# Moving the dots of fetched U rows between the stages of a PEER layer, and fewer row operations per group of V slabs

### What does this kernel compute?

```python
def peer(xn, wq, subkeys, u_tab, v_tab):
    ...
    idx = jnp.take_along_axis(cidx, top_p, axis=-1)     # 8 heads x 16 experts of 16384 per token
    gate = jax.nn.softmax(top_v, axis=-1)
    ...
    def block(args):
        xb, ib, gb = args
        h = jnp.einsum('md,med->me', xb, u_tab[ib])
        return jnp.einsum('me,med->md', gb * jax.nn.gelu(h, approximate=False), v_tab[ib])
```

### Which lines change?

The 128 dots were divided as 48 beside the gates (one per batch), 32 in the U tail (two per slab) and 48 in V (twelve per eight slabs). They become 72 beside the gates (one in even batches, two in odd ones), 36 in the tail and 20 in V (ten per eight slabs). The 128 additions of V rows go from twelve to ten per eight slabs. GpSimd issues its gathers in the gates stage in the same pattern of one and two.

```diff
-DOT_TAIL = 32
-DOT_GATE = N_BATCH
+DOTS_TAIL = [2, 2, 2, 3, 3, 3, 3] + [2] * 9
+DOT_TAIL = sum(DOTS_TAIL)
+DOT_GATE = N_BATCH + N_BATCH // 2
 DOT_V = P - DOT_GATE - DOT_TAIL
-V_STEP = 12
+V_STEP = 10
 V_DOTS = DOT_V // V_STEP
 V_ADDS = P // V_STEP
...
                     last.then_inc(S["hot1_ready"], 1)
-                    gather(b + GR - 1)
-                for n in range(N_BATCH + GR - 1, N_GATH):
+                    for n in range(3 * b // 2, 3 * (b + 1) // 2):
+                        gather(n + GR - 1)
+                for n in range(DOT_GATE + GR - 1, N_GATH):
                     gather(n)
...
                             hot_rows(q * 8 + (b + 1), q * (2 * TG) + 8 * (b + 1), (b + 1) % 2)
-                        dot(q * 8 + b, b % GR)
+                        for n in range(3 * b // 2, 3 * (b + 1) // 2):
+                            dot(q * 12 + n, n % GR)
...
                 for x in range(len(SEQ) - P_TAIL):
                     split_lo(dve, S_WQ + P_TAIL + x + AHEAD)
-                    if x < DOT_TAIL // 2:
-                        dot(DOT_GATE + 2 * x, 2 * x % GR)
-                        dot(DOT_GATE + 2 * x + 1, (2 * x + 1) % GR)
+                    for n in range(DOT_GATE + sum(DOTS_TAIL[:x]), DOT_GATE + sum(DOTS_TAIL[:x + 1])):
+                        dot(n, n % GR)
...
-                def eight_values(it, odd, it2, final, work=(), per=0, base=0):
+                def eight_values(it, odd, it2, final, work=(), per=0, base=0, turn=0):
...
                         for c in range(per * r // 8, per * (r + 1) // 8):
-                            work(base + c, c % GR)
+                            work(base + c, (turn + c) % GR)
```

More of the change, by code:

```diff
@@ L87 @@
 REGION = 53200
-assert N_SLABS == S_WG + 8 and DOT_V == 48 and (S_WQ + P_GATE) % RING == 0
+assert N_SLABS == S_WG + 8 and DOT_V == 20 and (S_WQ + P_GATE) % RING == 0
 C_ID, C_ONE, C_TRI, C_CHUNK, C_NEGT, C_POSD, C_M16, C_M32, C_M64 = [P * i for i in range(9)]
@@ L2044, in _ @@
                         eight_values(i2 * 2 + odd, odd, i2, False, dot, V_STEP,
-                                     i2 * (2 * V_STEP) + (odd * V_STEP + DOT_GATE + DOT_TAIL))
+                                     i2 * (2 * V_STEP) + (odd * V_STEP + DOT_GATE + DOT_TAIL),
+                                     odd * V_STEP + DOT_GATE + DOT_TAIL)
                 dve.wait_ge(S["gath_used"], P)
@@ L2056, in _ @@
                         eight_values(i2 * 2 + odd, odd, i2, False, add_row, V_STEP,
-                                     i2 * (2 * V_STEP) + (odd * V_STEP - V_DOTS * V_STEP))
+                                     i2 * (2 * V_STEP) + (odd * V_STEP - V_DOTS * V_STEP), (odd - V_DOTS) * V_STEP)
                 for it in range(V_DOTS + V_ADDS, NKEYS // 8):
@@ L2060, in _ @@
                     eight_values(it, it % 2, it // 2, it == NKEYS // 8 - 1, add_row,
-                                 P - V_ADDS * V_STEP if first else 0, V_ADDS * V_STEP)
+                                 P - V_ADDS * V_STEP if first else 0, V_ADDS * V_STEP, V_ADDS * V_STEP)
                     if first:
```

### What does the profiler show before the change?

How to read it: one execution, slowest core, us unless ns; L and a number is a source line. 1 busy time by engine, 2 the same in 40 slices (tenths; PEclk the granted TensorE clock), 3 DMA queues, 4 the chain that set the end, 5 groups by cost and what they waited for, 6 DMA issues and landing times.

```text
span 3653.8 us, 60398 instructions
## 1 busy us (share of the span) xinstructions
PE 3480.2 (95%) x19938; PEld 3274.3 (90%) x19938; DVE 2780.2 (76%) x5756; ACT 1522.4 (42%) x2306; POOL 1285.0 (35%) x1052
## 2 busy tenths in 40 slices
PE   7999999999998999999989999999999989999997
PEld 5878799999998999999868777999999989999996
DVE  6257588888887888888572675888988878888884
ACT  4334433336764333333343444333467633333333
POOL 0000001218774456666000000121277744566640
PEclk9999999999999999999989999999999999999998
DMA  3200144458889999999232002444588899999981
GB/s 134 75 30 1 54 148 140 143 166 290 299 293 356 378 379 385 371 381 375 74 103 75 18 1 76 148 148 148 183 295 296 298 356 390 380 376 379 373 336 61
DMA packets 266272, 814.24 MB, mean 223 GB/s; under 512 B 24816, under 2 KB 106992, under 8 KB 262512
## 3 DMA queue, kind: packets, MB, share of 16 engines
q1 hardware_dynamic: 92592, 339.06, 26.0%
q0 software_dynamic: 73728, 268.47, 19.4%
q10 hardware_dynamic: 99776, 204.50, 15.5%
HBM read 709.17 MB, written 102.76 MB: 222 GB/s over the span
## 4 chain that ended last, share of the span: by engine, by line
PE 68%; DMA 14%; DVE 9%; issue 4%; POOL 3%; ACT 1%; DVEq 1%; SPq 0%; ACTq 0%; POOLq 0%; PEldq 0%
PE bank L389 18%; PE bank L390 18%; PE bank L391 18%; DMA gath<-slabs,rows_of 8%; DMA gath<-u_rows,rows_of 6%; PE bank L1385 5%; POOL gath L551 3%; PE bank L1148 2%; DVE acc L2028 1%; DVE wlo L386 1%; PE bank L436 1%; PE bank L412 1%; PE bank L1341 1%; DVE act_w L1989 1%; DVE w_lo L1994 1%
## 5 line engine op out<-in xcount | busy, mean ns | idle before, releaser
L386 DVE TENSOR_TENSOR wlo<-raw,whi 128x1024 fp32r<-128x1024 f32 x636 | 804.1, 1265 | 412.7 <-ACT whi L379 383.0
L389 PE MATMUL bank<-act_hi,whi 128*128 128x384 f32 (+1 forms) x2944 | 1052.0, 357 | 12.6 <-DVE act_lo L466 6.2
L390 PE MATMUL bank<-act_lo,whi 128*128 128x384 f32 (+1 forms) x2944 | 1039.3, 353 | 0.0
L391 PE MATMUL bank<-act_hi,wlo 128*128 128x384 f32 (+1 forms) x2944 | 1038.7, 353 | 0.0
L379 ACT ACTIVATE whi<-raw 128x1024 fp32r<-128x1024 f32 x636 | 674.5, 1061 | 542.9 <-PE bank L391 514.9
L389 PE MATMUL bank<-w_hi,whi 128*128 128x384 f32 x2048 | 697.0, 340 | 41.7 <-DVE w_lo L1994 41.7
L390 PE MATMUL bank<-w_lo,whi 128*128 128x384 f32 x2048 | 692.1, 338 | 0.0
L391 PE MATMUL bank<-w_hi,wlo 128*128 128x384 f32 x2048 | 691.8, 338 | 0.0
L543 POOL TENSOR_TENSOR onehot<-onehot,cidx 128x800 f32<-128x800 f32 x56 | 123.9, 2244 | 1509.3 <-DVEq L1879 1509.3
L389 PEld LDWEIGHTS bank<-act_hi,whi 128*128 128x128 f32 x2944 | 557.1, 189 | 54.2 <-issue 6.2
L551 POOL DMA_INDIRECT gath<-slabs,rows_of x256 | 499.4, 1951 | 277.8 <-DVE acc L2028 238.2
(11 more groups left out here) (306 smaller groups left out, 3804.9 us busy)
## 6 DMA issues: line engine op xcount, KB each, us to landing
raw<-slabs SPq DMA_DIRECT2D x636, 512.0 KB, 4.5
hidden_dram<-hst ACTq DMA_DIRECT2D x256, 192.0 KB, 3.3
gates_dram<-stage ACTq DMA_DIRECT2D x24, 2048.0 KB, 7.6
h_sb<-hidden_dram ACTq DMA_DIRECT2D x64, 768.0 KB, 8.3
g_sb<-gates_dram ACTq DMA_DIRECT2D x32, 1536.0 KB, 20.5
gath<-u_rows,rows_of POOLq DMA_INDIRECT x256, 8.0
gath<-slabs,rows_of POOLq DMA_INDIRECT x256, 8.6
res<-x_t SPq DMA_DIRECT2D x1, 2048.0 KB, 9.2
```

The costliest lines, as they stand in the source:

```text
L386: nc.vector.tensor_tensor(wlo[k][:], raw[k][:], whi[k][:].bitcast(F32), ALU.subtract).then_inc(s_slab_lo, 1)
L389: nc.tensor.matmul(out, a_hi, b_hi, start=first, stop=False)
L390: nc.tensor.matmul(out, a_hi, b_lo, start=False, stop=False)
L391: return nc.tensor.matmul(out, a_lo, b_hi, start=False, stop=last)
```

### What were the times without the change?

| | |
|---|---|
| runs | 3657.48, 3658.39, 3646.56 us |
| profiled execution, span | 3653.8 us |
| TensorE busy | 3480.2 us (95%) |
| VectorE busy | 2780.2 us (76%) |
| ScalarE busy | 1522.4 us (42%) |
| GpSimd busy | 1285.0 us (35%) |
| gates stage, layer 0 and 1 | about 828 to 1110 and 2638 to 2919 us |
| U tail, then V, layer 0 | to about 1206, then to about 1770 us |

### What happened to the run time?

The edit cost 2.4% of the run time.

The changed kernel takes 3745.24 us (median of 4 runs, 3743.67 to 3751.51) against 3654.09 us of the kernel before in the same comparison: ratio 1.0245, 95% interval 1.0222 to 1.0269, slower. The profiled execution has a span of 3743.0 us where it was 3653.8.

The account below looks back on a forecast made before the run. TensorE paces the gates now; after the change GpSimd's order, its second gather waiting for VectorE's dot, would bound them. Sum: 3657 + 110 (gates) - 40 (V) + 6 (tail) = 3733 us, shaded to 3725; range 3655 to 3785.

Parts of the forecast that it names:

- The main cause: Gates: in odd batches GpSimd's second gather waits for VectorE's first dot of the same iteration, delaying its next rows; 110 us more.
- VectorE has room on average: Gates: VectorE can take the added dots; half a dot more per batch is 0.6 us.
- The term for the gates: Gates: two batches take 14.2 us instead of 11.9; 2.3 us for each of 24 pairs, twice: 110 us more.
- V: 40 us back: V: ten additions for twelve give back most of TensorE's lost time, about 20 us per layer, 40 in all.
- The tail: 6 us: U tail: four more dots cost VectorE 4.9 us, of which 3 per layer count, 6 in all.
- The strongest way to the other side: Gates: GpSimd's extra gather falls into hidden slack, 5.95 us per batch stays, V's gain stands alone: 3620 us; faster given 0.15.

### Why was the prediction right?

The kernel became slower by 91 us; 3725 us was forecast, with a range of 3655 to 3785, and 3745 was measured.

**The main cause held.** The forecast said that the change makes GpSimd issue two gathers in every odd batch of the gates stage, and that the second needs the buffer that VectorE frees with the first dot of that same iteration. GpSimd builds rows for TensorE's next batch only behind that gather. So the rows come too late: TensorE waits 100.1 us for them in 48 waits, where it waited 2.2 us before, and the gates stages of the two layers grow by 139.6 us. Putting the second gather of each pair behind the rows of the next batch, so that none waits for a dot of its own batch, and nothing else, brought the kernel from 3745 to 3667.5 us and the two stages down by 83 us. Putting such a wait into every batch of the kernel before, with its dots divided as they were, made that one 3823 us.

**VectorE's load was not the cause.** The forecast held that VectorE has room on average. Before, it was busy 240.6 of the 281.3 us of the stage; 24 more dots of 1.21 us make that 270 at most (263.9 were measured after the change). With all 72 dots in place, the second gathers put behind the next rows and one of GpSimd's three rows per batch given to VectorE as well, VectorE was busy 270.6 us and the stage took 284.0 and 283.2 us.

**The term for the gates was too small: 110 us forecast, 139.6 measured.** The forecast let a pair of batches take 14.2 us; it took 351.0 / 23.5 = 14.9. Its path was: 5.94 us from the end of the small matmuls to VectorE's dot, 1.2 for the dot, then the gather and GpSimd's rows, then 1.95 for the next small matmuls. For the gather and the rows it names 5.1 us in the rows read and 4.8 as an average, and its 12.3 us to the next start come out with 5.1 alone (with 4.8 it is 11.95 us, and 14 us less over the kernel). The trace after has 5.20 there as the mean of 46 waits, so this step was near. What was missed lies around it: 0.28 us from the dot to the gather and 0.13 from the rows to TensorE, both put at nothing, and 2.31 us for the small matmuls in place of 1.95. Of those behind the 48 waits, 30 took 2.05 us and 18, which ran partly at the lower granted clock, 2.45 to 3.37.

Seen from TensorE, the 139.6 us are 97.9 of idle time and 41.7 in which the same matmuls took longer (302.2 us where it was 281.3, per layer). The granted clock of the stage fell from 1.00 to 0.96, that is, part of the time at 1.2 instead of 2.4 GHz; 0.04 of 351 us is 14 us per layer. The rest of the 20.9, about 7 us, goes with the 24 waits even at full clock: with the second gathers moved the granted clock stayed at 1.00, and the same matmuls took 8.1 us longer with 27 waits.

**One limit hid behind the other, and the prediction did not see it.** The path was named as the sole loss. With the wait gone the stage still took 310 us per layer: GpSimd was busy or issuing throughout, 6.60 us per batch where TensorE needs 5.99. Half a gather more per batch costs it about 0.65 us (1293 ns each), and its rows got longer by as much. The same instruction takes 590 ns at best, 797 ns on average before the change (layer 0, 111.3 us over 141) and 1022 ns with the gathers moved. In that last trace the 64 rows that overlap no VectorE instruction with two inputs from SBUF took 607 ns on average and the 75 that overlap a dot or a split, which have two, took 1380; beside VectorE's other rows, which have one such input, they took 610. The Trainium skill has a rule that fits, in "SBUF — State Buffer", section "Who interferes with whom": a VectorE instruction with two SBUF inputs contends with a GpSimd instruction that reads SBUF, and the ports they share are an exclusive lock. The lengths agree with it; no run took the two-input instructions away, so the cause is read from overlaps in a trace and not from an experiment. At 607 ns per row GpSimd would need about 5.4 us per batch (an estimate: 6.60 less three times 0.415), under TensorE's 5.99. That the load was nearly all of the rest of the loss is shown: one row less on GpSimd brought the kernel from 3667.5 to 3611 us and the stage from 310 to 284.

**V: 40 us back was forecast, 67.0 measured.** The mechanism held: with ten row operations per eight slabs TensorE's waits for `w_lo` (the low part of V's weights, made by VectorE), 41.7 us, went to nothing. With the row operations put back to twelve they came back (V 569.6 and 560.7 us after 532.9 and 532.8), though fewer row operations were left in V than before the change. The forecast counted only the idle time. The matmuls themselves also took less, 532.9 us where it was 545.3 in layer 0 and 12.9 less in layer 1, while the granted clock rose from 0.98 to 1.00; 41.7 of idle time and 25.3 of shorter busy time are the 67.0. The rows that the forecast quotes had this already: before the additions TensorE made 487 matmuls in 84 us, and at that pace the 3078 of V take 531 us, 36 fewer than the 567.3 they took.

**The tail: 6 us forecast, 16.8 measured.** The forecast took a part of the 4.9 us per layer that four more dots cost VectorE. The stage grew by 8.8 and 8.0 us, in layer 0 by 8.5 us of idle time of TensorE and almost nothing else: about 6.2 more for the squares that VectorE adds up, 2.4 more for a result that ScalarE copies out. VectorE itself was 4.8 us longer busy and waited 4.0 us longer for fetched rows (15.7 where it was 11.7). The place of the four dots mattered little: with them behind the adding of the squares, and the gathers moved, the tail took 109.1 and 106.8 us where it took 109.5 and 108.3. Why the fetched rows come later, and whether that is what doubles the cost, stays open.

Two of the three misses in the sum go up (gates by 30, tail by 11) and one down (V by 27), which is why the total is only 12 to 20 us off. That closeness is luck; the direction is not. The strongest way to the other side, GpSimd's gather hidden and about 3620 us, is close to what the kernel gives once both the order and the row are mended: 3611 us.

### What carries over to other kernels?

When work is added in pairs to an engine that runs in program order, look at the second of the pair: find what frees its buffer, and what stands behind it in the queue for someone else. Room on average does not help where one instruction waits for another engine's work of the same round; here shifting it by one round took back 83 of 139.6 us. And when such a wait is taken out, add up the engine that waited, since its idle time may have hidden that it has no room left either.

When a stage is slowed by late inputs, compare matmuls per microsecond in it and outside it: the idle time alone gave 42 of 67 us in V.

### What did the runs show of the hardware?

Idle stretches of about 2 us were enough to bring down TensorE's granted clock: with 24 waits of 2.1 us on average, one in every 15 us, it was 0.96 over the stage of one layer, in layer 0 in nine separate stretches at 1.2 GHz, and the small matmuls behind 18 of the 48 waits took 2.45 to 3.37 us where they take 1.95. With 27 shorter waits (0.8 us on average) in the same stage it was 1.00. The kernel with waits in the gates paid for them about 1.4 times: 139.6 us for 100.1 us of waits.

GpSimd's 128x128 compare against a column took between 590 and 2662 ns with the gathers moved, for the same work. Its average (722, 797 or 1022 ns in three kernels) is no constant that can be taken over into a sum; it was 607 ns for those that ran beside no dot, no split and no first hot rows of VectorE.
